# Stick-breaking attention: where a first pass puts its fillers and V products

## What was changed

In each step of a first pass, both score groups are now issued first, then the column sum of the step before, then the filler if the step has one, and then all V products that the step has. On VectorE the evacuation of a filler moves behind the copy of the column sum of the same step. The lists of which step takes which filler and which V products stay as they were.

```diff
                 for i in range(n):
                     s = s0 + i
                     first_pass(s, 0)
-                    for v in av_mid.get(s, []):
-                        values(v)
-                    if s in slot:
-                        filler(s)
                     first_pass(s, 1)
                     if i > 0:
                         fold(s - 1)
-                    for v in av_end.get(s, []):
+                    if s in slot:
+                        filler(s)
+                    for v in av_mid.get(s, []) + av_end.get(s, []):
                         values(v)
...
                 for i in range(1, n):
                     s = s0 + i
-                    if s in item_at:
-                        filled(item_at[s])
                     part = steps[s]["half"] or steps[s]["diag"] == 0
                     e.wait_ge(fold_rdy, fold_no[s - 1])
...
                     ins.then_inc(cs_rdy, 1)
+                    if s in item_at:
+                        filled(item_at[s])
```

## The computation

```python
z = jnp.einsum('bhqd,bhkd->bhqk', qb, k, preferred_element_type=jnp.float32) * scale
visible = (kpos[None, :] < qp[:, None]) & key_ok[None, :]
log_1m = jnp.where(visible, jax.nn.log_sigmoid(-z), 0.0)
later = lax.cumsum(log_1m, axis=3, reverse=True) - log_1m
w = jnp.where(visible, jnp.exp(jax.nn.log_sigmoid(z) + later), 0.0)
return jnp.einsum('bhqk,bhkd->bhqd', w.astype(v.dtype), v, ...)
...
y = jnp.einsum('blgc,gcd->blgd', branches, w_branch)
merged = jnp.sum(g * y, axis=2)
return x + jnp.einsum('bld,de->ble', merged, w_out)
```

## Baseline

| | us |
|---|---|
| Time before, median of 3 runs | 1861.23 (1860.93 to 1896.9) |
| The profiled execution's own time | 1864.44 |
| Its span, slowest core (core 7) | 1862.9 |
| Spans of all cores | 1843.6 to 1862.9 |
| PE busy | 1688.6 (91%) |
| ACT busy | 1399.9 (75%) |
| DVE busy | 556.6 (30%) |
| POOL busy | 366.9 (20%) |
| Softplus of the first passes (ACT L1349, x592), busy; idle before | 544.4; 42.0 |
| Exp of the second passes (ACT L1356, x592), busy; idle before | 522.0; 15.3 |

### One profiled run, no edit

One profiled execution on the slowest core, in us unless ns is written; L12 is line 12 of the kernel. 1 busy time (PEld: TensorE's weight loads), 2 busy tenths in 40 slices (PEclk: granted clock), 3 DMA queues, 4 the chain that ended last, 5 costly groups with the idle time before them and its releaser, 6 DMA issues.

```text
span 1862.9 us, 38908 instructions; the slowest of 8 cores (1843.6 to 1862.9 us)
## 1 busy us (share of the span) xinstructions
PE 1688.6 (91%) x14192; PEld 740.5 (40%) x14192; DVE 556.6 (30%) x832; ACT 1399.9 (75%) x1681; POOL 366.9 (20%) x515
## 2 busy tenths in 40 slices
PE   1899999988999688899999999999989999999996
PEld 0344444433344233433344344444333343434445
DVE  1546666655101012122123141232122140312212
ACT  1356656542433289999999999999999999999991
POOL 0222222222233220011031030220001030212222
PEclk9899999999999869999999999999999999999999
DMA  6773544423454256455477474775435475657794
GB/s 169 218 220 112 175 139 145 136 63 103 138 156 144 72 155 143 126 133 119 131 191 149 123 152 139 168 154 145 131 96 130 125 152 153 142 147 136 170 197 91
DMA packets 273829, 264.90 MB, mean 142 GB/s; under 512 B 102160, under 2 KB 232336, under 8 KB 273520
## 3 DMA queue, kind: packets, MB, share of 16 engines
q1 hardware_dynamic: 166512, 176.38, 32.6%
q0 software_dynamic: 104336, 83.13, 22.5%
q10 hardware_dynamic: 2800, 2.91, 0.5%
HBM read 241.13 MB, written 42.21 MB: 152 GB/s over the span
## 4 chain that ended last, share of the span: by engine, by line
PE 28%; ACT 24%; issue 10%; DMA 1%; DVE 1%; ACTq 0%; POOL 0%; SPq 0%; POOLq 0%; DVEq 0%
ACT b_LW L1356 18%; PE b_Z L1019 9%; PE b_Z L1093 6%; ACT b_LW L1349 6%; PE b_Z L1053 4%; PE b_Z L1113 3%; PE b_Z L1104 3%; PE b_Z L1062 1%; PE b_Z L1024 1%; DMA b_V<-v_d 0%; PE b_Z L1073 0%; ACT L1351 0%; DMA b_KT<-kt_d 0%; DVE b_base L1288 0%; ACT L1342 0%
## 5 line engine op out<-in xcount | busy, mean ns | idle before, releaser
L1349 ACT ACTIVATE b_LW<-b_Z 128x1024 bf16<-128x1024 f32 (+1 forms) x592 | 544.4, 975 | 42.0 <-PE b_Z L1019 21.4
L1356 ACT ACTIVATE b_LW<-b_Z 128x1024 bf16<-128x1024 f32 (+1 forms) x592 | 522.0, 975 | 15.3 <-PE b_Z L1062 15.0
L1019 PE MATMUL b_Z<-b_QT,b_KT 64*128 64x256 bf16 (+1 forms) x4736 | 415.5, 273 | 86.5 <-ACT b_LW L1349 36.9
L1019 PEld LDWEIGHTS b_Z<-b_QT,b_KT 64*128 64x128 bf16 x4736 | 161.3, 95 | 373.9 <-issue 365.1
L1062 PE MATMUL b_Z<-b_LW,b_cb 128*128 128x512 bf16 (+1 forms) x1184 | 294.2, 371 | 0.0
L66 PE MATMUL ps<-xwo,wt 128*128 128x512 bf16 x896 | 203.2, 388 | 14.6 <-DVE fo L529 6.7
L1279 DVE CAST b_CS<-b_Z 128x512 bf16<-128x512 f32 (+1 forms) x127 | 79.2, 624 | 327.8 <-PE b_Z L1053 327.8
L1093 PE MATMUL b_Z<-b_LW,b_V 128*64 128x256 bf16 (+1 forms) x2368 | 162.0, 281 | 7.1 <-DMA b_V<-v_d 5.3
L955 POOL TENSOR_TENSOR f_mg<-f_m 128x512 bf16<-128x512 f32 (+1 forms) x40 | 41.8, 1048 | 604.3 <-DVE f_m L1246 604.3
L1281 DVE TENSOR_TENSOR b_CS<-b_Z,b_base 128x512 bf16<-128x512 f32 x152 | 105.0, 691 | 132.9 <-PE b_Z L1053 132.9
L1062 PEld LDWEIGHTS b_Z<-b_LW,b_cb 128*128 128x128 bf16 x1184 | 92.1, 98 | 127.0 <-issue 59.8
(11 more groups left out here) (103 smaller groups left out, 1439.8 us busy)
## 6 DMA issues: line engine op xcount, KB each, us to landing
b_KT<-kt_d SPq DMA_DIRECT2D x138, 512.0 KB, 4.5
b_V<-v_d SPq DMA_DIRECT2D x69, 512.0 KB, 5.1
xs<-hT SPq DMA_DIRECT2D x15, 2048.0 KB, 14.0
wst<-w_in SPq DMA_DIRECT2D x42, 512.0 KB, 5.1
f_wr<-w_br POOLq DMA_DIRECT2D x37, 256.0 KB, 6.8
v_d<-vo POOLq DMA_DIRECT2D x65, 128.0 KB, 3.7
kt_d<-kto POOLq DMA_DIRECT2D x64, 128.0 KB, 2.0
g_d<-fo POOLq DMA_DIRECT2D x64, 128.0 KB, 2.2
```

The source lines that it names most:

```text
L1019: ins = e.matmul(z[:, c0 + lo:c0 + 256], lhsT=KT[rh * 64:(rh + 1) * 64, sl, pp * 512 + j * 128:pp * 512 + (j + 1) * 128], rhs=QT[rh * 64:( ...
L1349: e.activation(out=cols(LW[:, s % RS, x * 1024:(x + 1) * 1024], 2, half), in_=cols(first_pass_bank(x), 2, half), func=AF.Softplus).then_in ...
L1356: e.activation(out=cols(LW[:, s % RS, x * 1024:(x + 1) * 1024], 2, half), in_=cols(second_pass_banks(s)[:, x * 1024:(x + 1) * 1024], 2, ha ...
```

## On the chip

The kernel now needs 1.5% more time.

The kernel became slower: 1.015 times the time before, with an interval of 1.012 to 1.018, which on 1861 us is 28 us (22 to 33). The runs after that count took 1887.37 and 1891.58 us; in two others one die ran at a lower clock (1985.46 and 2032.27 us), and they are left out of the ratio. The profiled execution took 1887.37 us, its slowest core (core 6) 1885.1 us.

What follows compares the result with a forecast made beforehand. The prediction took TensorE to set the pace in first passes with fillers. 28 us more for the steps, less 9 us back at pass starts, made +19 us on 1861 us: 1880 us, range 1867 to 1893 us.

Steps and rivals of the forecast that it cites:

- a loop over two steps: In first passes with fillers, the new order makes two steps take 0.50 + 2.08 + 1.62 = 4.20 us for 3.92 us.
- TensorE limited the passes before: In first passes with fillers TensorE never pauses and sets the pace, 1.96 us a step; ScalarE could do 1.91 us.
- The term for the steps: Some 197 full-width steps in first passes with fillers take 0.14 us more each, 28 us more.
- the second term: At the starts of four or five first passes, both score groups first give back about 2 us each, 9 us.
- the way to no slowdown: Every pass gives back some 2 us at its start and its end, 13 x 2 = 26 us, which leaves 1863 us.

## Afterwards

### Why the prediction was right, and which term was not

The forecast was 1880 us, 19 us more; measured were 28 us more, inside the range of 1867 to 1893 us on 1861 us.

The main cause is a loop over two steps: first score group, two activations on ScalarE, second score group of the next step, column sum, and the filler or V products behind it. The prediction put it together from a pass without fillers, which had this order already, and gave 4.20 us for two steps against 3.92. Measured after the change were 4.22 us, with the second score group waiting 0.34 us for ScalarE, and a gap of 0.45 us on ScalarE after every four activations. It is shown by taking it apart: with only the fillers moved the two steps took 4.61 us and the kernel 1.033 times the time before, with only the V products moved 4.62 us and 1.0275 times; with both moved and the fillers halved a full pair of steps still took 4.22 us; and with the fillers and every second step's V products cut ScalarE ran nearly through, 3.86 us, and the kernel took 0.991 times the time before.

Why half of the change costs more than the whole: work between the two groups of one step delays the second activation, and work behind the second group of the next step delays the first group after it. With both pieces at the same place of their steps each loop holds only one of them (about 1 us); with one piece at either place one loop holds both.

That TensorE limited the passes before, with work always at hand, was right: the change removed no work, and on core 7 TensorE was busy for 1688.6 us (91%) before and 1683.9 us (90%) after: its share fell because it now waits. In the same trace its wait for the softplus rose from 36.9 to 62.8 us, and its waits for VectorE in this stage did not change (3.1 and 2.0 us). The Trainium skill, TensorE: Matmul & The Clock Gate, The mechanism, says that matmuls start and end strictly in program order. The trace agrees: the V products whose weights and operands were old stand behind the waiting score group, and TensorE is idle for those 0.34 us.

The term for the steps, 197 steps times 0.14 us, 28 us, was near: the 13 passes with fillers lost 26.2 us in the mean of the eight cores, 17.9 to 31.8 us. (By the code 222 full-width steps stand in them, 208 with work between their groups, so the count was a little low.) What failed was the second term, 9 us given back at the starts of four or five passes, some 2 us each. The prediction read ScalarE's early waits of 1.34 and 0.94 us, in the eighth batch on core 7, as the work standing ahead of a second score group. After the change, with both groups first, that start still waits, once for 1.53 us. Timeline of ScalarE there, core 7, after:

```profile
1064.79 3.79 ACT L1347 ACTIVATE b_LW<-b_Z 128x1024 bf16<-128x1024 f32 x4
1070.11 3.77 ACT L1347 ACTIVATE b_LW<-b_Z 128x1024 bf16<-128x1024 f32 x4 [1.53 <-PE b_Z L1019]
```

That is 0.75 us back, not 2, and other starts came out up to some 2 us shorter or longer. In the first four steps of the 13 passes ScalarE stood idle for 18.4 us before and 17.6 us after (means of the eight cores), behind them for 8.9 us before and 40.0 us after. The work now stands ahead of the next step's groups. Timeline of the start of the sixteenth batch's first pass after, core 6:

```profile
1668.90 0.61 PE L1019 MATMUL b_Z<-b_QT,b_KT 64*128 64x256 bf16 x8 [1.75 <-ACT b_LW L1354]
...
1671.33 0.61 PE L1019 MATMUL b_Z<-b_QT,b_KT 64*128 64x256 bf16 x4 [1.25 <-ACT b_LW L1347]
1672.24 0.61 PE L1019 MATMUL b_Z<-b_QT,b_KT 64*128 64x256 bf16 x4 [0.30 <-ACT b_LW L1347]
...
1673.33 1.89 PE L1113 MATMUL b_Z<-f_mg,f_wr 128*128 128x512 bf16 x4
...
1675.15 1.03 PE L1019 MATMUL b_Z<-b_QT,b_KT 64*128 64x256 bf16 x8
...
1675.86 1.94 ACT L1347 ACTIVATE b_LW<-b_Z 128x1024 bf16<-128x1024 f32 x2 [1.89 <-PE b_Z L1019]
```

and busy time by stretches there (us, engine busy, then granted clock of TensorE, DMA share and GB/s):

```profile
1671.30:1673.30 2.00, 1.67 (x12) 0.43 (x12) 0.00 (x0) 2.00 (x3) 0.00 (x0) 0.50 0.00 0
1673.30:1675.20 1.90, 1.90 (x10) 0.48 (x8) 0.69 (x1) 0.67 (x1) 0.00 (x0) 0.50 0.00 0
...
1690.00:1700.00 10.00, 9.42 (x121) 5.25 (x116) 4.50 (x8) 8.77 (x10) 6.34 (x9) 1.00 0.96 155
```

The first filler took 1.89 us at a granted clock of 0.50, and 1.04 us at 1.00 later in a pass. In the kernel before the first filler of the eighth batch, from which the two waits were read, took 1.89 us too, at 0.50. So a good part of those waits was TensorE at half clock, which the order does not change: on core 6 this start of the sixteenth batch was at 0.50 in both kernels, and ScalarE waited 1.35 us before and 1.89 us after. The give-back was some 2 us in all (28 less 26.2, within what such sums resolve), not 9; nor the 26 us, 2 in every pass, on which the way to no slowdown stood. Without that term the forecast would have been 1889 us, which is 1861 times the measured 1.015. That the clock alone makes these waits was not tested by a run.

### What to carry to other kernels

Where two engines hand small buffers to and fro, walk the dependences over as many steps as the schedule repeats in, not over one: the pace is the longest loop, or the sum of an engine's work where that is longer, and work that stands behind a wait counts in it although neither engine is full. Work that needs nothing from the other engine belongs directly ahead of an instruction that must wait for it, here between the two score groups, and at the same place in every step. A change of two parts can cost less than either part alone, so a part that looks harmless is to be tried by itself before it is kept.

### What the runs showed of the hardware

At the start of the sixteenth batch's first pass TensorE ran at half its clock (granted 0.50, the level of 1.2 GHz, from 2.4 GHz at 1.00) for some 3 us on core 3 and some 7 us on core 6, in the kernel before and after alike, and the eighth batch's first filler of 1.89 us before tells of the same. Ahead of the stretch on core 6 after, shown above, it had waited 1.75 us for the last exp and, behind 16 short V products, 1.25 us for the first softplus. There a score group took 0.61 us for 0.39 us and a filler 1.89 us for 1.04 us.
